# Opening a two-layer decoder trunk chunk by chunk, and a second buffer for the gate chains

### Which function is being tuned?

```python
for l in range(2):
    mod = silu(c) @ w_ada[l] + b_ada[l]                      # 6144 values, one row for all tokens
    sh1, sc1, g1, sh2, sc2, g2 = split(mod, 6)
    h = rms_norm(x, norm1_g[l]) * (1 + sc1) + sh1            # needs sc1 and sh1: the first 2048 values
    gq, gk, gv, glr, gr, sq, sk, sv, ga, gb = split(h @ w_in[l])
    log_a = log_sigmoid(glr @ w2 + b2) / 16                  # the gates; cumulative sums in chunks of 64
    ya = gla(gq * exp(b), gk * exp(-b), gv, gr) @ w_up_a[l]
    yb = window_attention(sq, sk, sv, bias=rel_bias[bucket(dist)]) @ w_up_b[l]
    x = x + g1 * ((sigmoid(ga) * ya + sigmoid(gb) * yb) @ w_out[l])
    h2 = rms_norm(x, norm2_g[l]) * (1 + sc2) + sh2
    x = x + g2 * peer_ffn(h2)                                # 16384 experts, top 16 for each of 8 heads
```

### What does the change do?

The opening is rewritten. The 16 first rows of `w_ada` are loaded and reduced as eight pairs, the shift and the scale row of the same 128 channels, each in a transfer of its own (1 MB) and with six places; a pair is finished (bias added, scale formed) by itself and signals `mod_ready`. ScalarE does all scaling and shifting of chunk c as soon as pair c is finished, and no longer VectorE for every other one. TensorE takes units 0 and 1 together, chunk by chunk, in banks 0 and 1, with two bias bands ahead of each chunk in banks 2 and 3. The bands lie in three other places and are stored by three transfers, issued after four more entries of the ring have been asked for. The two splits of weights by ScalarE stand behind the scaling of x. In the gate chains the odd heads have a buffer `soft_odd` of their own, so ScalarE no longer waits for `decay` of the head before, and VectorE's part of each head comes one unit earlier. In the stage behind, unit 26 stands between the two updates of the first block, as other units did in the later blocks.

```diff
+            def load_first(c):
+                if c >= FIRST_PAIRS:
+                    sp.wait_ge(ada_used, 2 * (c - FIRST_PAIRS) + 2)
+                sp.dma_start(ada_first[:, c % FIRST_PAIRS], stream[0:N_ADA1].rearrange("(h n) p c -> n p h c", h=2)[c]
+                             ).then_inc(ada_first_loaded[c], 16)
+
+            load_first(0)
             sp.dma_start(x[:], x_in).then_inc(x_loaded, 16)
...
-            load_first(0, 4)
+            sp.dma_start(mask_s[:], mask_in).then_inc(band_loaded, 16)
+            load_first(1)
             load_listed(0, 0, 2)
-            load_first(4, 4)
-            load_first(8, 4)
-            for n in range(12, N_ADA1):
-                load_first(n, 1)
+            for c in range(2, KC):
+                load_first(c)
...
                 load_listed(l, 0 if l else 2, RAW)
-                if l == 0:
-                    sp.wait_ge(band_out, SH)
-                    sp.dma_start(band_d.rearrange("h (p c) -> p h c", p=P), band[:]).then_inc(band_stored, 16)
...
-                load_listed(l, RAW, swa)
+                load_listed(l, RAW, 2 * RAW)
+                if l == 0:
+                    sp.wait_ge(band_out, SH)
+                    bands = band_d.rearrange("h (p c) -> p h c", p=P)
+                    sp.dma_start(bands[:, 0:10], band_a[:]).then_inc(band_stored, 16)
+                    sp.dma_start(bands[:, 10:15], band_b[:]).then_inc(band_stored, 16)
+                    sp.dma_start(bands[:, 15:16], band_c[:]).then_inc(band_stored, 16)
+                load_listed(l, 2 * RAW, swa)
...
# ScalarE
+            def first_norm():
...
+                act.wait_ge(meansq, 1)
+                act.activation(small[:, 4:8], small[:, 4:8], ACT.Sqrt).then_inc(rstd, 1)
+                act.wait_ge(rstd, 1)
+                act.activation(xn[:, 2, :], x[:, 2, :], ACT.Copy, scale=small[:, 6:7]).then_inc(xn_act, 1)
+                split_next(0, 0)
+                split_next(0, 1)
+                for c in range(KC):
+                    done = hf_act if c % 2 else hf_ready
+                    act.wait_ge(mod_ready, c + 1)
+                    act.wait_ge(xT_mm, c + 1)
+                    if c >= 4:
+                        act.wait_ge(h_ready, c - 3)
+                    act.activation(hf[:, c % 4, :], ps[:, 4 + c % 4, :], ACT.Identity, scale=mod[:, 8 + c:9 + c],
+                                   bias=mod[:, c:c + 1]).then_inc(done, 1)
+                    act.wait_ge(done, c // 2 + 1)
+                    copy(h_hi[:, c, :], hf[:, c % 4, :]).then_inc(hhi_ready, 1)
+                    for h in (2 * c, 2 * c + 1):
+                        act.wait_ge(band_mm, h + 1)
+                        copy(band_at(h), ps[:, 2 + h % 2, 0:384]).then_inc(band_out, 1)
...
                     act.wait_ge(gate_mm, k + 1)
-                    if h:
-                        act.wait_ge(decay, k)
-                    step(act.activation(tmp[:, 0, :], ps[:, 2 + h % 2, :], ACT.Abs, bias=gb))
-                    step(act.activation(tmp[:, 0, :], tmp[:, 0, :], ACT.Exp, scale=-1.0))
-                    act.activation(tmp[:, 0, :], tmp[:, 0, :], ACT.Ln, bias=1.0).then_inc(soft, 1)
+                    step(act.activation(soft_of(h), ps[:, 2 + h % 2, :], ACT.Abs, bias=gb))
+                    step(act.activation(soft_of(h), soft_of(h), ACT.Exp, scale=-1.0))
+                    act.activation(soft_of(h), soft_of(h), ACT.Ln, bias=1.0).then_inc(soft, 1)
...
# TensorE
+            def first_units():
+
+                for c in range(4):
+                    norm_chunk(0, c)
+                pe.wait_ge(band_loaded, 16 * 9)
+                for c in range(KC):
+                    for h in (2 * c, 2 * c + 1):
...
+                        pe.matmul(o, rel[g:g + 32, h:h + 1].to_broadcast([32, P]), onehot[g:g + 32], start=True, stop=False)
+                        pe.matmul(o, const[g:g + 1, C_ONES:C_ONES + P], mask_s[g:g + 1], start=False, stop=True
+                                  ).then_inc(band_mm, 1)
+                    if c + 4 < KC:
+                        norm_chunk(0, c + 4)
+                    pe.wait_ge(h_ready, c + 1)
+                    if c == 0:
+                        pe.wait_ge(lo_ready, 2)
+                    w = slice(c * P, c * P + P)
+                    for u in range(2):
+                        o = ps[:, u, :]
+                        pe.matmul(o, w_hi[:, u, w], h_hi[:, c, :], start=c == 0, stop=False)
+                        pe.matmul(o, w_lo[:, u, w], h_hi[:, c, :], start=False, stop=False)
+                        mm = pe.matmul(o, w_hi[:, u, w], h_lo[:, c, :], start=False, stop=c == KC - 1)
+                        if c == KC - 1:
+                            mm.then_inc(unit_used, 1)
...
-                    if p:
-                        unit(l, U_SQ + 3 * p)
+                    between = U_SQ + 3 * p if p else U_SQ + 1
+                    unit(l, between)
                     updates(l, p, 1)
...
# VectorE
+            def first_norm():
+
+                first_pair(0)
+                first_pair(1)
+                dve.wait_ge(sumsq, TT)
+                step(dve.tensor_scalar(small[:, 4:8], small[:, 0:4], 1.0 / D, EPS, ALU.mult, ALU.add))
+                dve.reciprocal(small[:, 4:8], small[:, 4:8]).then_inc(meansq, 1)
+                first_pair(2)
+                scale_rows(0)
+                finish_pair(0)
+                for c in range(KC):
+                    if c + 3 < KC:
+                        first_pair(c + 3)
+                    if c + 1 < KC:
+                        finish_pair(c + 1)
+                    norm_lo(0, c)
...
+            def finish_pair(c):
+
+                dve.wait_ge(ada_used, 2 * c + 2)
+                step(tt_op(mod[:, c:c + 9:8], mod[:, c:c + 9:8], cols[:, 0, V_BADA + c:V_BADA + c + 9:8], ALU.add))
+                dve.scalar_tensor_tensor(out=mod[:, 8 + c:9 + c], in0=mod[:, 8 + c:9 + c], scalar=1.0,
+                                         in1=cols[:, 0, V_N1 + c:V_N1 + c + 1], op0=ALU.add, op1=ALU.mult
+                                         ).then_inc(mod_ready, 1)
...
-                    n = m - (U_V + 4)
+                    n = m - (U_V + 3)
                     if 0 <= n < 2 * GH:
                         (decayed if n % 2 else decay_of)(l, n // 2)
```

More of the change, by code:

```diff
@@ L49 @@
 ROW0 = 9
-BAND_BANKS = (0, 1, 4, 5, 6, 7)
+FIRST_PAIRS = 6
 PICK0 = 20
@@ L227, in trunk @@
     Z = 94.875
-    ada_first = at("ada_first", Z + 32, [P, N_ADA1, 1024])
+    ada_first = at("ada_first", Z + 32, [P, FIRST_PAIRS, 2, 1024])
     v_g = at("v_g", Z + 0, [P, TT, D])
@@ L241, in trunk @@
     attnT = at("attnT", Z + 98, [P, 2, GH, P])
+    soft_odd = at("soft_odd", Z + 98, [P, SEQ])
     state = at("state", Z + 102, [P, 2, GH, DV])
@@ L324, in trunk @@
     mask_s = at("mask_s", Z + 98, [P, 384])
-    band = at("band", 48, [P, SH, 384])
+    band_a = at("band_a", Z + 0, [P, 10, 384])
+    band_b = at("band_b", 84.5, [P, 5, 384])
+    band_c = at("band_c", Z + 108, [P, 1, 384])
     ident = const[:, C_IDENT:C_IDENT + P]
@@ L337, in trunk @@
         ada_used, hi_ready, lo_ready, unit_used = sem("ada_used"), sem("hi_ready"), sem("lo_ready"), sem("unit_used")
-        c_loaded, ada_first_loaded = sem("c_loaded"), [sem(f"ada_first_loaded{b}") for b in range(7)]
+        c_loaded, ada_first_loaded = sem("c_loaded"), [sem(f"ada_first_loaded{b}") for b in range(KC)]
+        band_loaded, mod_ready = sem("band_loaded"), sem("mod_ready")
         col_act, col_dve, row_done = sem("col_act"), sem("col_dve"), sem("row_done")
@@ L412, in state_at, with band_at, soft_of @@
             return state[:, c % 3, h, :] if c % 3 < 2 else state_2[:, h, :]
+        def band_at(h):
+            return band_a[:, h, :] if h < 10 else band_b[:, h - 10, :] if h < 15 else band_c[:, 0, :]
+        def soft_of(h):
+            return soft_odd[:] if h % 2 else tmp[:, 0, :]
         @block.sync
@@ L460, in _ @@
             sp.dma_start(const[:], const_in).then_inc(consts_loaded, 16)
-            sp.dma_start(mask_s[:], mask_in).then_inc(consts_loaded, 16)
             sp.dma_start(cols[:], cols_in).then_inc(consts_loaded, 16)
+            def load_first(c):
[4 more added lines that the diff above has]
+            load_first(0)
             sp.dma_start(x[:], x_in).then_inc(x_loaded, 16)
-            def load_first(n, count):
-                sp.dma_start(ada_first[:, n:n + count, :], stream[n:n + count].rearrange("n p c -> p n c")
-                             ).then_inc(ada_first_loaded[n // 4 if n < 12 else n - 9], 16)
-            load_first(0, 4)
+            sp.dma_start(mask_s[:], mask_in).then_inc(band_loaded, 16)
+            load_first(1)
             load_listed(0, 0, 2)
-            load_first(4, 4)
-            load_first(8, 4)
-            for n in range(12, N_ADA1):
-                load_first(n, 1)
+            for c in range(2, KC):
+                load_first(c)
             for half in range(2):
@@ L486, in _ @@
```

(104 more changed lines are left out.)

### What did one profiled run look like?

One profiled execution on the slowest core, in us unless ns is written; L12 is line 12 of the kernel. 1 busy time (PEld: TensorE's weight loads), 2 busy tenths in 40 slices (PEclk: granted clock), 3 DMA queues, 4 the chain that ended last, 5 costly groups with the idle time before them and its releaser, 6 DMA issues.

```text
span 3944.3 us, 48797 instructions
## 1 busy us (share of the span) xinstructions
PE 3871.2 (98%) x18074; PEld 3132.9 (79%) x18074; DVE 2774.9 (70%) x4573; ACT 1516.9 (38%) x2246; POOL 1318.1 (33%) x760
## 2 busy tenths in 40 slices
PE   6999999999999999999999999999999999999999
PEld 5777778888888888888877678788888888887887
DVE  5626558988777758888765363489787776588886
ACT  3536533343333333333344373433433333433332
POOL 2432333440000017777334223334300000386772
PEclk9999999999999999999999999999999999999999
DMA  7544342666776579999745342237677764899995
GB/s 278 194 159 155 113 139 98 220 234 246 275 262 220 201 258 395 363 358 357 266 162 208 133 134 81 85 111 245 230 258 263 257 241 179 311 368 355 353 353 200
DMA packets 411804, 918.96 MB, mean 233 GB/s; under 512 B 38352, under 2 KB 176464, under 8 KB 409968
## 3 DMA queue, kind: packets, MB, share of 16 engines
q1 hardware_dynamic: 327600, 664.77, 48.6%
q0 software_dynamic: 45056, 134.38, 9.2%
q10 hardware_dynamic: 38976, 117.66, 7.7%
HBM read 794.00 MB, written 256.90 MB: 266 GB/s over the span
## 4 chain that ended last, share of the span: by engine, by line
PE 83%; issue 7%; POOL 4%; DVE 3%; DMA 2%; ACT 1%; SPq 0%; POOLq 0%; ACTq 0%; DVEq 0%
PE ps L1011 14%; PE ps L1012 14%; PE ps L1013 14%; PE ps L1029 10%; PE ps L1031 10%; PE ps L1030 10%; POOL w_lo L961 4%; PE ps L1352 2%; PE ps L1253 1%; PE ps L1257 1%; PE ps L1255 1%; DMA raw<-in_stream_dram 1%; PE ps L1220 1%; PE ps L1234 1%; PE ps L1210 1%
## 5 line engine op out<-in xcount | busy, mean ns | idle before, releaser
L569 ACT ACTIVATE w_hi<-raw 128x1024 fp32r<-128x1024 f32 x504 | 533.5, 1059 | 1599.1 <-PE ps L1013 1330.5
L1011 PE MATMUL ps<-h_hi,w_hi 128*128 128x512 f32 x2784 | 1092.3, 392 | 1.6 <-ACT gel L877 0.6
L1012 PE MATMUL ps<-h_hi,w_lo 128*128 128x512 f32 x2784 | 1085.8, 390 | 0.0
L1013 PE MATMUL ps<-h_lo,w_hi 128*128 128x512 f32 x2784 | 1085.1, 390 | 0.0
L961 POOL TENSOR_TENSOR w_lo<-raw,w_hi 128x1024 fp32r<-128x1024 f32 x244 | 619.0, 2537 | 1118.3 <-ACT w_hi L569 1118.3
L966 POOL DMA_INDIRECT acts<-expert_act,e_act x256 | 366.6, 1432 | 1246.0 <-DMA expert_act<-gel 1168.6
L1011 PEld LDWEIGHTS ps<-h_hi,w_hi 128*128 128x128 f32 x2784 | 522.0, 187 | 119.0 <-issue 9.7
L1013 PEld LDWEIGHTS ps<-h_lo,w_hi 128*128 128x128 f32 x2784 | 521.2, 187 | 112.7
L1012 PEld LDWEIGHTS ps<-h_hi,w_lo 128*128 128x128 f32 x2784 | 521.5, 187 | 101.4
L1755 DVE TENSOR_TENSOR w_lo<-raw,w_hi 128x1024 fp32r<-128x1024 f32 x192 | 234.9, 1224 | 276.4 <-ACT w_hi L569 276.4
L974 POOL DMA_INDIRECT down<-expert_down,e_row x256 | 332.4, 1298 | 224.1 <-DVE y L1892 96.8
(11 more groups left out here) (271 smaller groups left out, 6072.2 us busy)
## 6 DMA issues: line engine op xcount, KB each, us to landing
raw<-in_stream_dram SPq DMA_DIRECT2D x648, 512.0 KB, 3.5
expert_down<-in_stream_dram SPq DMA_DIRECT2D x256, 512.0 KB, 5.2
expert_act<-gel ACTq DMA_DIRECT2D x256, 256.0 KB, 2.1
raw_more<-in_stream_dram SPq DMA_DIRECT2D x128, 512.0 KB
expert_gate<-gatebuf ACTq DMA_DIRECT2D x12, 4096.0 KB, 12.9
a_in<-expert_act SPq DMA_DIRECT2D x128, 384.0 KB
g_in<-expert_gate SPq DMA_DIRECT2D x128, 384.0 KB
ada_first<-in_stream_dram SPq DMA_DIRECT2D x3, 2048.0 KB, 20.4
```

Source lines behind the costliest of these rows:

```text
L569: return act.activation(o, i, ACT.Copy)
L1011: pe.matmul(o, w_hi[:, s, w], mov_hi[:, c, :], start=c == 0, stop=False)
L1012: pe.matmul(o, w_lo[:, s, w], mov_hi[:, c, :], start=False, stop=False)
L1013: mm = pe.matmul(o, w_hi[:, s, w], mov_lo[:, c, :], start=False, stop=c == KC - 1)
```

### How fast was the old version?

| | us |
|---|---|
| median of 3 executions (lowest, highest) | 3938.44 (3938.33, 3940.66) |
| the profiled execution: time / span | 3946.07 / 3944.3 |
| PE busy (share of the span) | 3871.2 (98%) |
| DVE busy | 2774.9 (70%) |
| ACT busy | 1516.9 (38%) |
| POOL busy | 1318.1 (33%) |
| chain that ended last: PE / issue / POOL / DVE / DMA / ACT | 83% / 7% / 4% / 3% / 2% / 1% |

### Did it help?

The kernel needs nearly the same time, 0.21% less.

The changed kernel takes 3930.86 us (median of 20 runs, 3928.78 to 3941.60) against 3940.02 us for the kernel before (20 runs, 3938.20 to 3943.15): 9.2 us less, ratio 0.9979 with a 95% interval of 0.9973 to 0.9985. That lies in the range given, 3911 to 3932, but it is little more than half of the two gains of 8 us that the forecast added up, and half of the 18 us between 3922 and this median of the kernel before.

A forecast was written before the change was run, and what follows sets the result against it. TensorE, busy 98% behind the opening, was taken as the bound, so time is won where it stands still. 8 us from the opening and 8 us from the gate chains led to 3922 us, range 3911 to 3932.

The forecast's parts named there:

- the two gains of 8 us: Unit 2 starting 8 us earlier in the opening, and 4 us of TensorE's gate-chain waits back in each of two layers.
- Opening, forecast 8 us gained: Opening of the kernel: unit 2 starts near 56 us, where before it started at about 63.8; 8 us gained.
- VectorE would be the limit: Opening: VectorE's reductions, finished pairs, lower parts and scaling set the pace, through at about 50 us; last matmuls end 51.5 to 52.
- the forecast's own prices: Opening, VectorE's work per chunk: two reductions 2.3 us, a finished pair 0.4 us, a lower part 0.65 us.
- The eighth pair: Opening loads: at 417 GB/s, without the 3 MB of bands among them, the last pair is in at about 33 us.
- The stretching by GpSimd: Opening: VectorE's work is lengthened while GpSimd makes lower weights of units 0 and 1, the same 4.3 us as before.
- unit 2 waits for its split: End of the opening: with units 0 and 1 ending together, the split takes 1.1 us on ScalarE and 2.4 on GpSimd.
- the way to the other side: Band store near 56 us takes 19.6 us, starves units, TensorE clock drops: 3947 us; chance of slower 0.04.
- Gate chains, forecast 4 us in a layer: Gate chains: ScalarE no longer blocks on VectorE; of TensorE's 5.6 us standing still per layer, 4 come back.
- Moved unit, forecast none to 1.8 us: Unit 26, moved between two updates: may give up to 1.8 us, none of it counted.

### Why was the prediction only half right?

**The main cause.** The whole gain comes from the gate chains and the moved unit, and the new opening gives half of it back. With the gate chains' second buffer and VectorE's earlier place put alone into the kernel before, it took 3925.2 us, 14.7 less. With the new opening alone it took 3949.1 us, 9.3 more. Putting unit 26 back in the changed kernel cost 4.7 us. The sum is -10.1, and the whole change measured -9.2. The gain is TensorE's idle time around the gates, and the clock that fell behind it; the loss is that TensorE now makes the bias bands between the chunks, and that the stores of the bands delay the load of unit 4.

**Opening, forecast 8 us gained, measured 9.3 lost: wrong.** The forecast had unit 2 start near 56 us; it started at 63.9, no earlier than before.
- The step that failed is that VectorE would be the limit and the last chunks' matmuls would follow it at once, ending at 51.5 to 52 us. They ended at 60.9. The sum had no term for the matmuls of the bias bands, two bands in every chunk, 1.5 us of TensorE beside 1.55 us for the units and, in the first four, 0.4 us for transposes. Before, they ran while TensorE waited for x; now they stood in the path. TensorE had no idle time from 34.6 to 60.9 us, and the chunks came 3.5 and then 3.1 us apart. With the bands made ahead of the chunks, the last ones came 1.4 to 1.6 us apart and the kernel took 3927.3 us, 3.6 less than the changed one. In that run VectorE reached its last reduction 3.1 us later, because ScalarE copied bands before it squared x, so the bands' full price in the chunks is larger and not measured.
- VectorE itself was about 2 us later than forecast. It began the third pair at 23.3 us and not at 21, because the load landed then. Its last reduction ended at 48.3; by the forecast's own prices for what is left behind it (three finished pairs and four lower parts, 3.8 us) it would have been through at about 52 (an estimate), not 50. That is the smaller part of the 9 us by which the last matmuls were late. The eighth pair was in at 35.5 us, not 33, but nothing waited for it. The stretching by GpSimd came nearly as forecast, 4.2 us for 4.3, half of it on a reduction (3.35 us in place of 1.22) and half on the scaling of x (4.14 us for three in place of 2.08). The Trainium skill, page "GPSIMD Engine Reference", section "Key points", says that GpSimd shares its SBUF interfaces with VectorE, and that they contend where a VectorE instruction has two inputs in SBUF; by the reductions the trace agrees.
- That both units now end together and unit 2 waits for its split was forecast at 3.5 us; it was 3.0 us of idle time. What followed was not in the sum: after four matmuls at the full rate eight ran at 1.2 GHz. The first 15 took 5.2 us, where at 2.4 GHz, with 0.81 us for the first three and 0.68 for each three behind, they take 3.5: 1.6 us lost.
- The burst of 3 MB of stores was named as the way to the other side, issued near 56 us and 19.6 us long, and then given nothing in the sum. It was issued at 64.2 to 68.8 us, ahead of the load of unit 4. So this load was asked for at 68.8 us, 4.9 us after the entry before it, and landed 8.3 us later. TensorE was left idle for 4.0 us, and a second stretch of 1.6 us at the lower clock followed. With the stores in nine pieces between the loads the kernel took 3924.8 us, 6.0 less.
- In the trace of the kernel with the new opening alone, set against the kernel before, unit 2 starts 0.7 us later (64.38 and 63.71), TensorE idles 4.1 us ahead of unit 4, and the two stretches at the lower clock cost 1.6 and 2.3 us: 8.7 of the 9.3 us.

**Gate chains, forecast 4 us in a layer, measured 7.3: right in its mechanism, too small.** The forecast's step was that ScalarE, blocked on VectorE's `decay`, delayed `v_g` and the splits. Of 5.6 us of idle time 0.7 was left, so 4.9 came back, not 4, and a fourth wait of 0.4 us went too. The term left out was the clock: behind the idle time of 3.1 us the kernel before ran eight matmuls at 1.2 GHz, 1.6 us more than at full clock. Together this is 6.9 us.

**Moved unit, forecast none to 1.8 us, measured 4.7: mis-sized.** Unit 26 fills a wait of 1.8 us for the state in each layer, so 3.5 us of idle time. In three traces without the move (the new opening alone, the gate chains alone, unit 26 put back) the lower clock followed that wait in layer 0 and cost 1.6 us. The sum, 5.1 us, is near the 4.7 measured. In the kernel before, the clock stayed high behind the same wait.

**The total was in the range because two errors met**: the opening was 17 us too good in the forecast, and the gates and the unit together 11 us too small. That it lay in the range was luck.

### What carries over to other kernels?

When an opening is cut into chunks, add up for every engine all that a chunk now holds, small side work included: work that used to hide in a wait goes onto the path when the wait is filled. A store that is put off lands among loads that are needed at once, and here the loads behind it in the queue were also asked for later; cut it into pieces between them, and look at the depth of the ring just behind it. Price an idle stretch of TensorE of 3 to 4 us as itself plus some 1.6 us of half clock, both when one is removed and when one is made; in these traces it was mostly 1.6 to 2.8 us and once nothing.

### What did the runs show of the hardware?

- The lower clock is not the same from trace to trace. An idle time of 2.96 to 2.97 us ahead of unit 2 was followed by 1.2 GHz in the changed kernel and in four variants of it (the new opening alone, the bands made ahead, unit 26 put back, bands ahead with spread stores), but not with the stores spread alone. A wait of only 1.76 us was followed by it in three traces and not in that of the kernel before. In one execution the first two chunks ran at the durations of 1.2 GHz and unit 2 came 5.5 us later, which fits the wide spread of the changed kernel's runs (3928.8 to 3941.6 us against 3938.2 to 3943.2). The Trainium skill, page "TensorE: Matmul & The Clock Gate", section "What's actually happening", says that one kernel shows different numbers of slow matmuls from run to run. The traces here are in line with it, but each is of another kernel, so none shows it for one.
- A load of 512 KB asked for right behind 3 MB of stores on the same queue landed 8.3 us after its issue, against a median of 3.9, and was asked for 4.9 us after the entry ahead of the stores. That entry, of the same size and asked for 0.4 us ahead of the first store, landed in 4.2 us.
